# Last Fourier output group computed by mirrored halves, its row sums on GpSimd, and the two tokens' tail chains interleaved

## The edit

The fourth group is computed like the first three: the four back halves first, then the summed rows for token 0, then for token 1, and the two tiles come out as a sum and a difference (`last_part`). The row sums of units 4 to 15 go from VectorE to GpSimd. The weights' ring has six places in this stage (`pq` and `mix` move away from two of them), and the high parts of the last group have eight buffers. The modulation units are taken at earlier steps, the first MLP splits are put ahead of the tail, and the VectorE chains of the two tokens are interleaved.

```diff
 def free_after(step):
 
+    if BY_TOKEN[1] <= step < ML_H:
+        return FN_H + (21 + (step - BY_TOKEN[1]) // 2 if step % 2 else 1)
...
-    for s in (19, 20, 21, 22):
+    for s in (7, 10, 12, 15):
...
-IDLE = 17
+IDLE = (6, 14)
...
-FN_SLOTS = (0, 1, 2, 3, 4, 5, 0, 1, 2, 3, 0, 1, 4, 5, 2, 3)
-SLOT = [u % RAW for u in range(FN_H // 2)] + list(FN_SLOTS) + [u % RAW for u in range(ML_H // 2, END_H // 2)]
-assert ML_H // 2 - FN_H // 2 == len(FN_SLOTS)
-
-
-ADDED_AT = (0, 2, 6, 8, 10, 12, 16, 18)
...
+        zlast = at("zlast", [P, MT, 512], A + 4)
         zero_sum = at("zero_sum", [P, KT // 2, P + 1], A + 12)
-        pq = at("pq", [P, 2, 2, SEQ], 48)
-        mix = at("mix", [P, 2, 2, SEQ], 52)
+        pq = at("pq", [P, 2, 2, SEQ], A + 17)
+        mix = at("mix", [P, 2, 2, SEQ], A + 21)
...
+            if BY_TOKEN[1] <= step < ML_H:
+                i = (step - BY_TOKEN[1]) // 2
+                return (whi[i] if step % 2 else early[1][:, i, :])[:, 0:n]
...
-            if FN_H <= step < BY_TOKEN[1] and step % 2 == 0:
+            if FN_H <= step < ML_H and step % 2 == 0:
                 act.wait_ge(both_added, fourier_unit(step) + 1)
             else:
                 arrived, n_in = loaded(step)
                 act.wait_ge(arrived, n_in)
-            if step >= HIR:
+            if ML_H <= step < ML_H + HIR:
+                act.wait_ge(token_done, 6)
...
-                    sp.wait_ge(f_lo, MIXED_N[3])
...
+                    pool.wait_ge(both_added, 4)
+                    for i in range(4, 16):
+                        u = FN_H // 2 + i
+                        pool.wait_ge(raw_in[SLOT[u]], 16 * TURN[u])
+                        nc.gpsimd.tensor_tensor(raw[SLOT[u]][:, 0:1024], raw[SLOT[u]][:, 0:1024], raw[SLOT[u]][:, 1024:],
+                                                ALU.add).then_inc(both_added, 1)
...
             def back_copied(n):
-                act.wait_ge(half_used, FN_H + 8 * n + 8)
+                if n < 3:
+                    act.wait_ge(half_used, FN_H + 8 * n + 8)
+                else:
+                    act.wait_ge(token_done, 6)
                 if n >= 2:
                     act.wait_ge(both_out_of, n - 1)
                 nc.scalar.activation(back[:, n % 2, :], bank(7 - 4 * (n % 2) - (n + 1) % 2)[:, :], ACT.Copy).then_inc(back_out, 1)
 
-            def other_tile(t, part):
-
-                rest, own = slice((1 - t) * P + 1, (2 - t) * P), slice(t * P, t * P + 1)
-                nc.scalar.activation(H[:, part, 8:, rest], H[:, part, 0:8, rest].bitcast(F32), ACT.Copy)
-                w = nc.scalar.activation(H[:, part, 8:, (1 - t) * P:(1 - t) * P + 1], H[:, part, 0:8, own].bitcast(F32), ACT.Copy)
-                if part:
-                    w.then_inc(f_hi, 1)
-
-            for s in range(32):
-                if s and FN_H + s + AHEAD < ML_H:
+            def both_squared(n):
...
+            for s in range(24):
+                if s:
                     split_hi(act, FN_H + s + AHEAD)
-                if s in (12, 14):
-                    other_tile(0, (s - 12) // 2)
-                if s in (28, 29):
-                    other_tile(1, s - 28)
                 if s and s % 8 == 0:
                     back_copied(s // 8 - 1)
                 if s > 8 and s % 8 == 1:
-                    n = s // 8 - 1
-                    act.wait_ge(both_out_of, n + 1)
-                    row_squares([otok[:, t, n * 512:(n + 1) * 512] for t in range(MT)], n)
-                    act.wait_ge(row_sq, 2 * (4 * DEPTH + n) + 2)
-                    act.sem_inc(acc_act, 1)
+                    both_squared(s // 8 - 1)
+            for s in range(27, 31):
+                split_hi(act, FN_H + s)
+            back_copied(2)
+            split_hi(act, FN_H + 31)
+            both_squared(2)
+            back_copied(3)
+            for s in range(AHEAD):
+                split_hi(act, ML_H + s)
             for t in range(MT):
-                token_end(1, t)
-                row_square(acc[1][:, t * 512:(t + 1) * 512], 3, t)
+                act.wait_ge(both_out_of, 3 + t + 1)
+                row_square(zlast[:, t, :], 3, t)
                 x_squares(1, t)
...
-                if t == 0:
-                    split_hi(act, ML_H)
-                    split_hi(act, ML_H + 1)
...
+            def last_part(t):
+                if t == 0:
+                    dve.wait_ge(token_done, 7)
+                    dve.wait_ge(back_out, 4)
+                else:
+                    dve.wait_ge(half_used, ML_H)
+                tt(zlast[:, t, :], bank(1 + t), back[:, 1, :], ALU.subtract if t else ALU.add).then_inc(both_out_of, 1)
+                dve.wait_ge(both_out_of, 3 + t + 1)
+                tt(otok[:, t, 1536:], zlast[:, t, :], rowb[:, 1536:], ALU.mult).then_inc(row_out, 1)
+
+            def last_rows_sum(t):
+                dve.wait_ge(row_sq, 2 * (4 * (DEPTH + 1) - 1) + t + 1)
+                nc.vector.tensor_reduce(sc[:, OM + t:OM + t + 1], sc[:, PS + PN * t:PS + PN * t + PN], AX_X, ALU.add).then_inc(o_ms, 1)
+
+            def last_x(t):
+                dve.wait_ge(row_out, 2 + t + 1)
+                dve.wait_ge(o_rstd, DEPTH - 1 + 2 + t + 1)
+                for c in (slice(0, D // 2), slice(D // 2, D)):
+                    nc.vector.scalar_tensor_tensor(X[:, t, c], otok[:, t, c], sc[:, OR + t:OR + t + 1], X[:, t, c],
+                                                   ALU.mult, ALU.add).then_inc(x_new, 1)
+
+            def last_x_sum(t):
+                dve.wait_ge(x_part, 4 + 2 * t + 2)
+                nc.vector.tensor_reduce(sc[:, MS + 2 + t:MS + 3 + t], sc[:, XP + XN * t:XP + XN * t + XN], AX_X, ALU.add).then_inc(x_ms, 1)
+
+            def last_norm(t, parts):
+                dve.wait_ge(x_rstd, DEPTH + 2 + t + 1)
+                for c in parts:
+                    nc.vector.tensor_scalar(xn[:, t, c], X[:, t, c], sc[:, RS + 2 + t:RS + 3 + t], None, ALU.mult).then_inc(x2_xn, 1)
...
+            for s in range(24):
                 mod_added(FN_H + s)
-                if s in ADDED_AT:
-                    added(4 + ADDED_AT.index(s))
-                if s and FN_H + s + AHEAD < ML_H:
+                if s:
                     split_lo(dve, FN_H + s + AHEAD)
...
+            for s in range(27, 32):
+                split_lo(dve, FN_H + s)
+            both_parts(2)
+            both_scaled(2)
+            for s in range(AHEAD):
+                split_lo(dve, ML_H + s)
             dve.wait_ge(x_in[0], 128)
-            for t in range(MT):
-                if t:
-                    split_lo(dve, ML_H)
-                token_residual(1, t, acc[1], rowb)
-                if t:
-                    split_lo(dve, ML_H + 1)
-                token_norm(1, t)
-                for c in XN_PART if t else (slice(0, D // 2), slice(D // 2, D)):
-                    nc.vector.tensor_scalar(xn[:, t, c], X[:, t, c], sc[:, RS + 2 + t:RS + 3 + t], None, ALU.mult).then_inc(x2_xn, 1)
+            last_part(0)
+            last_rows_sum(0)
+            last_x(0)
+            last_part(1)
+            last_x_sum(0)
+            last_rows_sum(1)
+            last_norm(0, (slice(0, D // 2),))
+            last_x(1)
+            last_norm(0, (slice(D // 2, D),))
+            mods_added(GAP_PASS, GAP_SUMS)
+            dve.wait_ge(mod_out, GAP_PASS + 1)
+            nc.vector.scalar_tensor_tensor(A2[:, :], mod(4), 1.0, ng(2), ALU.add, ALU.mult).then_inc(a2_ready, 1)
+            last_x_sum(1)
+            last_norm(1, XN_PART)
...
             pe.wait_ge(both_out_of, 2)
+            o = fourier_parts(3)
+            for i in range(4):
+                step = BY_TOKEN[1] + 2 * i
+                pe.wait_ge(lo_ready, step + 2)
+                back_half(step + 1, o[2], i == 0, i == 3).then_inc(token_done, 1)
             for t in range(MT):
-                o = acc[1][:, 512 * t:512 * t + 512]
-                for i in range(8):
-                    step = BY_TOKEN[1] + i
-                    if t == 0:
-                        pe.wait_ge(lo_ready, step + 1)
-                    if i == 1:
-                        pe.wait_ge(f_hi, MIXED_N[3] + 3 + t)
-                    if i == 7:
-                        zero_part(3, o, t)
-                    w = plain_half(step, o, t, i == 0, i == 7)
+                for i in range(4):
+                    if i == 3:
+                        zero_part(3, o[t], t)
+                    w = both_half(BY_TOKEN[1] + 2 * i, o[t], t, i == 0)
                     if t:
-                        w.then_inc(half_used, 1)
+                        w.then_inc(half_used, 2)
                 if t == 0:
                     w.then_inc(token_done, 1)
...
+            mod_sums(GAP_PASS, GAP_SUMS)
+            pe.wait_ge(both_out_of, 4)
+            for i in range(IDLE[0]):
+                mm(banks[:, 1 + 2 * (i % 2), :], Hhi[:, 0, 0:P], Hhi[:, 0:2, :], True, True)
             pe.wait_ge(acc_act, ACT0 + 2)
-            pe.wait_ge(acc_dve, DVE0 + 2)
-
```

(68 more changed lines are left out.)

## The computation

```python
def fourier_mix(h):
    B, L, D = h.shape
    hg = h.astype(F32).reshape(B, L, FNET_GROUPS, FNET_GROUP_DIM)   # 8 groups of 256
    return jnp.fft.fftn(hg, axes=(1, 3)).real.reshape(B, L, D).astype(h.dtype)
...
        h_lat = modulate(rms_norm(x, norm_g[i, 0]), sh1, sc1)
        if mixer == 0:
            y_lat = fourier_mix(h_lat) @ fnet_w_out[slot]
...
        x = x + g1 * rms_norm(y_lat, norm_g[i, 1])
        x = x + g2 * rms_norm(sqrelu_mlp(modulate(rms_norm(x, norm_g[i, 2]), sh2, sc2), w_mlp_in[i], w_mlp_out[i]), norm_g[i, 3])
```

## Where the time went without the edit

| what | value |
|---|---|
| median of three runs | 1662.57 us |
| the profiled execution: time, span | 1661.89 us, 1660.0 us |
| TensorE matmul busy | 1649.4 us, 99% |
| VectorE, ScalarE, GpSimd busy | 72%, 52%, 2% |
| granted TensorE clock | 1.00 |
| VectorE low parts (L513) | 561 of 1190 ns |
| ScalarE high parts (L506) | 561 of 1030 ns |

### Its profile

How to read it: one execution, slowest core, us unless ns; L and a number is a source line. 1 busy time by engine, 2 the same in 40 slices (tenths; PEclk the granted TensorE clock), 3 DMA queues, 4 the chain that set the end, 5 groups by cost and what they waited for, 6 DMA issues and landing times.

```text
span 1660.0 us, 22308 instructions
## 1 busy us (share of the span) xinstructions
PE 1649.4 (99%) x8906; PEld 1424.6 (86%) x8906; DVE 1203.4 (72%) x1298; ACT 862.3 (52%) x1225; POOL 34.8 (2%) x53
## 2 busy tenths in 40 slices
PE   9999999999999999999999999999999999999998
PEld 8899888888889988888888788888888888888886
DVE  6888788888977877889779678776654555556655
ACT  7676656444656665644466654434444444434443
POOL 0000000000100000000030000000000000000000
PEclk9999999999999999999999999999999999999999
DMA  9698798999788878899677379887655665666553
GB/s 337 219 319 274 265 325 290 319 355 346 261 281 286 277 265 286 267 336 370 221 257 258 101 245 320 323 301 234 198 180 191 190 190 190 225 183 195 184 202 127
DMA packets 225495, 423.03 MB, mean 255 GB/s; under 512 B 10168, under 2 KB 93272, under 8 KB 223064
## 3 DMA queue, kind: packets, MB, share of 16 engines
q1 hardware_dynamic: 223312, 418.38, 74.4%
q10 hardware_dynamic: 2080, 3.22, 0.5%
HBM read 417.35 MB, written 14.70 MB: 260 GB/s over the span
## 4 chain that ended last, share of the span: by engine, by line
PE 91%; DVE 4%; issue 2%; ACT 2%; DMA 1%; SPq 0%; POOL 0%; POOLq 0%; ACTq 0%; DVEq 0%
PE banks L517 90%; DVE wlo L513 1%; DVE modacc L1320 1%; DMA modw<-in_w_mod 1%; ACT whi L506 1%; PE banks L1909 1%; PE banks L1871 0%; DMA raw<-w_back 0%; DVE otok L1239 0%; DVE H L1239 0%; DVE mix L1239 0%; ACT junk L830 0%; PE banks L1880 0%; DVE raw L1239 0%; DVE X L1281 0%
## 5 line engine op out<-in xcount | busy, mean ns | idle before, releaser
L513 DVE TENSOR_TENSOR wlo<-raw,whi 128x1024 fp32r<-128x1024 f32 (+2 forms) x561 | 663.7, 1190 | 349.7 <-ACT whi L506 347.3
L506 ACT ACTIVATE whi<-raw 128x1024 fp32r<-128x1024 f32 (+2 forms) x561 | 573.3, 1030 | 552.6 <-PE banks L517 506.8
L517 PE MATMUL banks<-H,whi 128*128 128x512 f32 x2048 | 659.6, 398 | 0.7 <-DVE H L1239 0.7
L517 PEld LDWEIGHTS banks<-H,wlo 128*128 128x128 f32 x2048 | 384.9, 188 | 88.4
L517 PE MATMUL banks<-whi,Y 128*128 128x512 f32 x1472 | 456.1, 390 | 0.2 <-DVE wlo L513 0.2
L517 PE MATMUL banks<-H,wlo 128*128 128x256 f32 x2048 | 402.7, 278 | 0.0
L517 PEld LDWEIGHTS banks<-whi,Y 128*128 128x128 f32 x1472 | 276.3, 188 | 58.8 <-issue 1.2
L517 PEld LDWEIGHTS banks<-H,whi 128*128 128x128 f32 x2048 | 317.2, 189 | 1.8 <-issue 0.8
L517 PE MATMUL banks<-wlo,Y 128*128 128x512 f32 x768 | 298.8, 389 | 0.0
L1320 DVE SCALAR_TENSOR_TENSOR modacc<-modw,cvx,modacc 128x1024 f32<-128x1024 f32 x188 | 240.6, 1280 | 16.2 <-DMA modw<-in_w_mod 15.8
L517 PEld LDWEIGHTS banks<-wlo,Y 128*128 128x128 f32 x768 | 144.2, 188 | 29.7
(11 more groups left out here) (261 smaller groups left out, 1381.7 us busy)
## 6 DMA issues: line engine op xcount, KB each, us to landing
modw<-in_w_mod SPq DMA_DIRECT2D x192, 512.0 KB, 6.7
raw<-in_w_in SPq DMA_DIRECT2D x72, 1024.0 KB, 6.4
raw<-in_w_mlp_in SPq DMA_DIRECT2D x64, 1024.0 KB, 5.6
raw<-in_w_mlp_out SPq DMA_DIRECT2D x64, 1024.0 KB, 5.1
raw<-in_w_o SPq DMA_DIRECT2D x32, 1024.0 KB, 7.4
w_back<-in_w_fnet SPq DMA_DIRECT2D x32, 256.0 KB
raw<-in_w_fnet SPq DMA_DIRECT2D x16, 512.0 KB, 6.6
raw<-w_back SPq DMA_DIRECT2D x16, 512.0 KB, 7.8
```

The costliest lines, as they stand in the source:

```text
L506: nc.scalar.activation(hi_part(step, n), raw[SLOT[u]][:, (step % 2) * n:(step % 2) * n + n], ACT.Copy).then_inc(hi_ready, 1)
L513: nc.vector.tensor_tensor(wlo[SLOT[u]][:, part], raw[SLOT[u]][:, part], hi_part(step, n).bitcast(F32), ALU.subtract).then_inc(lo_ready, 1)
L517: return nc.tensor.matmul(o, a, b, start=start, stop=stop, skip_group_check=True)
```

## Measured

New time over old: 1.0049, so close to no change.

The kernel became slower: 1669.18 us (median of 7 runs, 1667.57 to 1675.37) against 1662.57 us, a ratio of 1.0049 with a 95% interval of 1.0039 to 1.0059. The profiled execution took 1667.57 us with a span of 1665.8 us, 5.8 us more than the span before.

The account below looks back on a forecast made before the run. The prediction took TensorE to bound this stretch: -5.6 us for matmuls, -2.4 for waits, +1.8 for the tail and -1.1 for early MLP splits gave -7.3 us, from 1662.6 to 1655.2 us, range 1651.5 to 1658.8.

Parts of the forecast that it names:

- term for the waits: TensorE's waits for halves of weights in the Fourier product would vanish, worth 2.4 us.
- eight row sums from VectorE: Work the change takes off VectorE, one reason given why the 2.4 us of TensorE waits would go.
- all three waits of TensorE: Waits for halves of weights of 1.03, 0.73 and 0.68 us, one behind a held load, two behind late splits; expected to go.
- one doubt about GpSimd: Twelve 1024-column adds at over 5 us each would hold the last unit's back half 8 to 10 us; time about 1665 us.
- small GpSimd additions: GpSimd's only adds before the change, 129 wide, read as 0.55 us, at worst 1.36, to judge its speed.
- The last group's 24 fewer products: Last Fourier group goes from 98 to 74 products of 512 columns at 0.232 us each, worth 5.6 us.
- The tail: From the end of the Fourier matmuls to the restart of the steady MLP stream, 12.3 us before; lengthened by 1.8 us.
- the crowded token chains: In the tail, token 1 follows token 0's chain of about 7.5 us by only 5.6 us; with an extra subtraction, +1.8 us.
- the splits done ahead: The MLP's first three splits, one of which stood in the tail, are done earlier, giving back about 1.1 us.

## Review

### Why the prediction was wrong

The prediction gave 1655.2 us (1651.5 to 1658.8), faster by 7 us. The kernel came out at 1669.18 us, about 7 us slower than before (1662.57 us), a side to which the prediction gave a chance of 0.05. (Its own sum, -7.3 us off 1662.6, is 1655.3; the 0.1 us plays no part.)

**The main cause.** The change moved twelve row sums to GpSimd, and while GpSimd adds two tiles of SBUF, a VectorE operation that reads two tiles of SBUF stands still until the addition ends. The trace shows a low part of 3.42 us that ends 1.08 us after the GpSimd sum it met, where one that meets none takes 1.21. The twelve sums ran 2.89 us each, 34.6 us in sum, and each of them held up one VectorE operation: eight low parts, two scalings of rows and two smaller ones. Against the means of before, VectorE lost 27 x 0.487 + 4 x 0.541 us in low parts, 6 x 0.738 in the scaling of rows, and some 4 us in smaller operations (a copy of 128x4 from 0.17 to 2.11 us, a combination of 128x254 from 0.42 to 2.63): about 24 us. The move had freed it of eight sums, 9.8 us; all twelve, made by VectorE itself, take 14.6. VectorE became the engine that TensorE waits for: its waits for low parts went from 2.4 to 8.8 us. With GpSimd's sums cut to 8 columns and nothing else altered the kernel took 1656.25 us, and no low part was late. That is 13 us less than the change, or 12 when each is set against the kernel before as measured beside it (1661.64 and 1662.57 us). With the twelve sums whole but made by VectorE it took 1659.16 us, 10 us less than the change. With unused GpSimd additions of twelve times 1024 columns put into the kernel before, that kernel rose to 1681.36 us, against 1661.64 without them.

The Trainium skill has this in "SBUF — State Buffer", section "Who interferes with whom": a VectorE instruction with two SBUF inputs contends with a GpSimd instruction that reads SBUF, and one with at most one SBUF input does not, outside the two-port modes. The trace agrees on both sides: `otok<-otok,rowb` doubled to 1.42 us and `otok<-banks,back` stayed at 0.68, though four of its six ran beside a sum. The copy of 128x4 reads one tile only and was held all the same (2.11 us for 0.17); no run here shows in which mode it ran. For the two-port modes the page also says that whoever issues first has the shared ports for the whole instruction. Here it went that way with two inputs as well: ten of GpSimd's sums took 2.61 to 3.42 us, each begun while a two-input VectorE operation ran (the one at 913.21 us beside a low part that began at 913.01), and the next such operation of VectorE then stood for the rest of the sum. The two that began beside `otok<-banks,back`, with its input in PSUM, took 2.40 us. The first of them, in the timeline of the changed kernel (start us, us, engine, operation):

```profile
883.69 1.29 DVE L1247 TENSOR_TENSOR otok<-banks,back 128x512 f32<-128x512 f32 x2
884.14 2.40 POOL L829 TENSOR_TENSOR raw<-raw 128x1024 f32<-128x1024 f32 x1 [3.90 <-DMA raw<-w_back]
```

**The step that failed.** In its term for the waits, -2.4 us, the prediction put the sums down as "eight row sums from VectorE" taken away and expected all three waits of TensorE to go. They became nine, of 8.8 us. It priced the work by where it is issued and not by what it shares. Its one doubt about GpSimd was its speed: it would have to exceed 5 us for a sum to be late, and the time would then be about 1665 us. The speed was fine at 2.89 us, so that route never opened; the damage came at VectorE, which the doubt did not look at. The sign stood in the trace of before. The prediction read the small GpSimd additions as "0.55 us, at worst 1.36" and did not ask why one shape takes such different times:

```profile
848.92 0.46 POOL L817 TENSOR_TENSOR zero_sum<-AB 128x129 f32<-128x129 f32 x1
849.43 1.23 DVE L513 TENSOR_TENSOR wlo<-raw,whi 128x1024 fp32r<-128x1024 f32 x1 [0.64 <-ACT whi L506]
849.61 1.36 POOL L817 TENSOR_TENSOR zero_sum<-AB 128x129 f32<-128x129 f32 x1
850.57 1.48 DVE L1239 TENSOR_TENSOR raw<-raw 128x1024 f32<-128x1024 f32 x1
```

With VectorE idle the addition took 0.46 us. The one begun beside a low part took 1.36 and ended 0.31 us after it, and the row sum of VectorE that began under that addition took 1.48 us instead of 1.22.

**The terms that hold where VectorE has room.** The last group's 24 fewer products and the vanished waits were put at -5.6 and -2.4 us. With GpSimd's sums cut to 8 columns the Fourier product took 67.4 us from its first matmul (859.13) to its last (926.51), against 76.1 before (857.75 to 933.88): -8.7 us, so the pair of terms was a little small: the wait of 1.03 us, for one, set the starts of two matmuls 1.41 us apart (869.90 and 871.31) in place of 0.23. (In that run the product began 1.4 us later than before, so the whole span gained less, 6.3 us.) With the twelve sums made by VectorE the stretch is 71.8 us, 4.3 less than before. In the changed kernel it is 857.47 to 938.55, 81.1 us.

**The tail.** It was put at +1.8 for the crowded token chains and -1.1 for the splits done ahead. The prediction measured the tail to 946.15 us, which is behind the first 16 matmuls of the MLP. From the last Fourier matmul to the first of the MLP it grew from 8.7 us (933.88 to 942.61) to 10.2 us (938.55 to 948.78), +1.5, and the first MLP steps gave back about 0.4 us. Of the growth 0.7 is the subtraction in front of token 1's squares, and 0.8 the power of token 0, which GpSimd made just before that of token 1 (two in 1.38 us, where one takes 0.56). So the growth came by the forecast way, and the return was put too large: +1.1 in sum where +0.7 was forecast. With the sums cut to 8 columns the tail was the same 10.2 us.

**The account.** Before to after: the Fourier product +5.0 us (76.1 to 81.1), its start 0.3 us earlier, the tail and the first MLP steps +1.1. That is +5.8, all of the difference between the two profiled spans. At 0.2276 us each, the pace with the sums cut to 8 columns, the 296 products would take 67.4 us; the other 13.7 us went to the waits for low parts, with the slower start behind each, and about 1.6 us of them to a slower TensorE clock behind the longest wait.

**What the order may cost.** The back halves in front of token 0 need their splits early. With the sums made by VectorE the kernel took 1659.16 us, 0.15% below the kernel before, and four waits of 3.3 us in sum stood in that group. With the sums cut to 8 columns there were none. So the cost is small at most and needs a VectorE that is nearly full; how much of it is the order was not tried apart.

### What to carry to other kernels

Before work is moved from VectorE to GpSimd, list what VectorE does in the same stretch: where its operations read two SBUF tiles, an elementwise GpSimd operation takes a large part of its own duration away from VectorE, here 24 us for 34.6. The move only pays if it replaces more VectorE time than that, and here the same sums would have taken VectorE 14.6 us. Look in the trace of before for a GpSimd operation of one shape with very different times. After the change, read the mean of the same group of instructions in both traces first: here the low parts, of unchanged shape, grew from 1.22 to 1.71 us because they were blocked, though the profile put TensorE's waits down to VectorE. Additions that nobody needs, put into the old kernel, are a cheap test of such a price before anything is built on the move.

### What the runs showed of the hardware

A GpSimd addition of 128x1024 float32 took 2.40 us at best. The Trainium skill, "GPSIMD Engine Reference", section "Elementwise — side-by-side cycle accounting", has 4.497 us for 2048 columns, from which an estimate of 2.25 us for half as many follows; the trace is near it. Halving the additions did not help: the 24 additions of 512 columns in the kernel before took 1.29 us at best and 2.0 on average, most of them 2.1 to 2.2 us, begun beside a two-input VectorE operation.

A very small VectorE operation is hit as hard as a large one: a copy of 128x4, with one input only, took 2.11 us beside a sum, the usual being 0.17.

Behind the longest wait TensorE's clock fell, as the windows of the changed kernel show (busy us of each engine, granted clock, DMA share, GB/s):

```profile
873.00:876.00 3.00, 3.00 (x10) 2.30 (x9) 3.00 (x2) 0.00 (x0) 2.75 (x1) 0.53 0.75 276
```

The granted clock is 0.53, so nearly the whole stretch ran at 1.2 GHz and not at 2.4, after TensorE had been idle for 2.41 us. The twelfth matmul behind that wait began 4.2 us after the first (872.54 to 876.73); before the change, behind the wait at the same place, it was 2.6. Before the change its longest wait there was 1.03 us and the clock stayed at 1.00. A long wait did not always bring it: with the unused additions, waits that ended at 875.42 us (2.96 long) and 899.08 us (2.88 long) had a mean clock of 0.66 behind them, from 875 to 880 and from 899 to 903 us, and behind a third (2.85 long) it stayed at 1.00. The changed kernel's seven runs spread over 7.8 us, those of before over 2.7, and its slowest, 1675.37 us, had a mean clock of 0.997; that such falls make the spread was not tested.
